# Moving the multiplication of the expert gates by their GELU values from ScalarE to VectorE

## The chip, the cores and the metric

The kernel runs on one core of one Trainium2 chip. The metric is the device time in microseconds (us). The engines are named PE (TensorE), ACT (ScalarE), DVE (VectorE), POOL (GpSimd) and SP (SyncE).

## The reference

A two-layer decoder trunk on 256 positions of width 1024, all in float32. Layer 0 mixes the positions with an S5 state-space layer and a GLU; layer 1 with dilated-window attention (three groups of 16 heads each). Each mixer is followed by a product-key layer of single-neuron experts (PEER): for each position, 8 heads choose 16 of 16,384 experts each, so 128 rows of 1024 numbers are fetched from `u_tab` and 128 from `v_tab`.

```python
def chunk_fn(args):
    hc, ic, gc = args                       # 128 positions, 128 experts each
    act = jnp.einsum('cd,ckd->ck', hc, u_tab[ic])
    return jnp.einsum('ck,ckd->cd', gc * jax.nn.gelu(act), v_tab[ic])
```

The product `gc * gelu(act)` is what the change is about.

## The kernel before

The 256 positions are two chunks of 128. There are four PEER phases: layer 0 chunk 0, layer 0 chunk 1, layer 1 chunk 0, layer 1 chunk 1. A phase has 128 steps. In a step POOL gathers, by an indirect DMA, one row of 2048 floats (u and v of an expert) into each of the 128 partitions, 1 MB in all (the partitions hold four experts of each of 32 positions: `QUAD` = 4, `TG` = 32). The rows land in a ring of 8 slots (`RING`), and POOL may refill a slot once PE is done with it (semaphore `v_pe`).

The work behind the gathers goes in pairs of steps, 64 pairs to a phase. For each pair u:

1. DVE writes `S[:, u % 2]`, a 128x64 tile: a fixed 0/1 pattern times the softmax gates of the pair (L851, semaphore `gated`). It needs PE to be done with pair u - 2, since S has two buffers.
2. DVE takes the dot products of the u rows with the hidden state, one instruction per step with an accumulator read behind it (L856). After the second it signals `dots_ready`.
3. ACT applies the GELU to the two dot products (L646, `gelu_ready`), and multiplies each half of S by its value with two copies with a scale (L651, `s_ready`).
4. PE multiplies S with the v rows: eight matmul records per pair (L383), accumulated over the phase in two PSUM banks, and signals `v_pe`.

Each engine has one list of instructions and works it off in order. On every engine the pairs of a phase are laid by hand between the work of the next chunk or layer: `g.at(phase, n)` issues that engine's part of all pairs up to number n. So the gathers of a phase run beside the S5 stage, projections, attention and top-k that come next, and each such stage is tied to pair numbers (`S5_AT`, `GLU_AT`, `QKV_AT`, `HEADS_AT`, `WO_AT`).

What stands between the pairs:

- Top-k of the experts, in four quarters, each of four parts on DVE (`best_of_halves`, `sum_pairs`, `best_of_sums`, `find_experts`), with one pair ahead of each part, in the last phase three. After the fourth part ACT's `gate_quarter` copies the chosen indices and gates into `lay`: 16 small copies (L698), a cast (L701). It also takes an exp, so the table for GELU is loaded again afterwards. Quarter 0 is done at the end of the phase ahead, quarters 1 to 3 at the start of their own.
- The S5 stage (chunk 1 of layer 0 with gathers beside it): eight rounds; in each DVE rotates (L957 to L963), runs eight scans (L972) and four products, with one pair ahead of the scans and three between the products and the next rotation.
- Layer 1: a norm, whose square root is ACT's (L669) with a table load of its own; 18 projections with weights in two buffers of 2 MB (L414, loaded by SP), with RoPE on DVE; then 16 heads in two halves: scores on PE (L537), mask and maximum on DVE (L1139), exp and a copy of the transposed result on ACT (L737, L745), values on PE (L562). Chunk 0 has one key block and a pair per two heads, chunk 1 two key blocks and a pair per head.
- At a phase's end DVE adds the result to X, and PE and ACT spread the next chunk's hidden state over the partitions (L399, L664).

Of the kernel before, what the change touches and what calls it, by code (L numbers as in the profile page):

```python
# [29 lines left out]
ALU = mybir.AluOpType  # L30
ACT = mybir.ActivationFunctionType
AX = mybir.AxisListType

P = 128
# [20 lines left out]
TG = P // QUAD  # L55
# [32 lines left out]
def build(nc, x, gains, lam, b_in, c_out, d_skip, w_glu, w_qkv, w_o, w_q, keys, experts, consts,  # L88
          masks, out):
    ctx = ExitStack()  # L90
    with ctx:
        def sb(name, shape, dt=F32):
            return ctx.enter_context(nc.sbuf_tensor(name, shape, dt))

        def sem(name):
            return ctx.enter_context(nc.semaphore(name))
# [16 lines left out]
        gelus = sb("gelus", [P, 2, 2])  # L113
        S = sb("S", [P, 2, 2, TG])
# [28 lines left out]
        def spread(ap, axis, shape):  # L143
            return ap.unsqueeze(axis).to_broadcast(shape)
# [95 lines left out]
        gelu_ready = sem("gelu_ready")  # L240
        gated = sem("gated")
        s_ready = sem("s_ready")
# [389 lines left out]
        def _(act):  # L632
# [7 lines left out]
            def slot(s):  # L640

                u, second = divmod(s, 2)
                if not second:
                    return
                act.wait_ge(dots_ready, u + 1)
                act.activation(gelus[:, u % 2, :], dots[:, u % 2, :],  # L646
                               ACT.Gelu_apprx_tanh).then_inc(gelu_ready, 1)
                act.wait_ge(gated, u + 1)
                act.wait_ge(gelu_ready, u + 1)
                for i in range(2):  # L650
                    last = act.activation(S[:, u % 2, i, :], S[:, u % 2, i, :], ACT.Copy,  # L651
                                          scale=gelus[:, u % 2, i:i + 1])
                last.then_inc(s_ready, 1)

            g = Gather(slot)

            def spread_h(phase):
# [173 lines left out]
        def _(v):  # L831
# [7 lines left out]
            def slot(s):  # L839

                u, second = divmod(s, 2)
                phase, at = divmod(s, STEPS)
                n, j = divmod(at, QUAD)
                c, b, i = phase % NC, u % 2, s % RING
                if not second:
                    if at % QSTEPS == 0:
                        v.wait_ge(idx_ready, QUARTERS * phase + at // QSTEPS + 1)
                    if u >= 2:
                        v.wait_ge(v_pe, u - 1)
                    shape = [P, 2, TG]  # L850
                    v.tensor_tensor(S[:, b], spread(own, 1, shape),  # L851
                                    spread(lay[:, c, 1, j:j + 2, n], 2, shape), ALU.mult).then_inc(gated, 1)
                if n == 0:
                    v.wait_ge(hrep_ready, 2 * QUAD * phase + 2 * j + 2)
                v.wait_ge(landed[i], 16 * (s // RING + 1))
                last = v.tensor_tensor_reduce(ring[:, i, 0:D], ring[:, i, 0:D], Hrep[:, j, :],  # L856
                                              1.0, 0.0, ALU.mult, ALU.add, dots[:, b, second:second + 1])
                if not second:
                    return
                last.then_inc(dots_ready, 1)  # L860

            g = Gather(slot)

            def peer_end(phase):
# [410 lines left out]
```

## Time and profile before

| | |
|---|---|
| time, median of 3 runs | 1896.66 us (1895.19 to 1904.93) |
| profiled execution, its own time | 1895.19 us |
| its span, first to last instruction | 1893.4 us |
| PE / DVE / POOL / ACT busy | 70% / 63% / 32% / 27% of the span |
| gathers (POOL's queue) | 536.9 MB, 70.0% of 16 DMA engines' span |
| weights and the rest (SP's queue) | 147.26 MB, 18.8% |
| HBM rate over the span | 361 GB/s |
| mean granted PE clock | 0.838 of full speed |

The profile is one execution. Busy shares are means over stages that have different limits; a stage has to be read by itself, by the windows view and the timeline. An engine's idle time costs nothing where another engine or the DMA engines are full. In a row of the timeline the first number is the start in us from the span's begin and the second the length of one instruction, or of a run of equal ones; the words in brackets give the idle time ahead of it and what ended it.

### The profile page before, as it was taken

How to read it: one execution, taken by the hardware profiler on the slowest of the kernel's cores; microseconds unless marked ns; L12 is line 12 of the kernel's file. 1: busy time of each engine (PE TensorE's matmuls, PEld its weight loads, DVE VectorE, ACT ScalarE, POOL GpSimd, SP SyncE). 2: the span in 40 equal slices, each digit the busy share in tenths (PEclk: the TensorE clock that was granted, in tenths of full speed). 3: DMA queues.
4: the chain of work that ended last, by engine and by line, in shares of the span. 5: the costliest groups of instructions: out<-in, count | busy, mean ns of one | idle time of the engine just before them, and what ended most of it. 6: DMA issues, size and time to landing. Idle time of an engine off the chain costs nothing.

```text
span 1893.4 us, 17103 instructions
## 1 busy us (share of the span) xinstructions
PE 1316.2 (70%) x5696; PEld 549.2 (29%) x5696; DVE 1188.5 (63%) x2986; ACT 508.8 (27%) x1410; POOL 598.1 (32%) x519
## 2 busy tenths in 40 slices
PE   1569444556696697898787659979988886555454
PEld 1237101112271233433344113344344441001000
DVE  8953988887364964434446587554454477777554
ACT  4012331111222333313312132272163131222111
POOL 0001234344323222223322422333233234444442
PEclk9888677778896898898889769999999986677877
DMA  7016989999999799799799979999999999999997
GB/s 296 1 67 242 357 316 357 380 372 382 425 424 383 307 425 423 301 424 409 297 405 422 422 276 411 426 412 380 425 409 386 421 381 367 399 408 400 422 422 292
DMA packets 88648, 685.26 MB, mean 362 GB/s; under 512 B 12144, under 2 KB 12272, under 8 KB 14320
## 3 DMA queue, kind: packets, MB, share of 16 engines
q0 software_dynamic: 73728, 536.90, 70.0%
q1 hardware_dynamic: 14832, 147.26, 18.8%
q8 instruction: 45, 0.74, 0.2%
q14 instruction: 43, 0.35, 0.0%
HBM read 683.08 MB, written 1.05 MB: 361 GB/s over the span
## 4 chain that ended last, share of the span: by engine, by line
PE 33%; DMA 29%; DVE 26%; ACT 6%; issue 4%; POOL 2%; POOLq 0%; SPq 0%; another core or an unknown queue 0%; ACTq 0%; DVEq 0%
DMA ringmem<-experts,lay 16%; PE ps L383 11%; DMA wt<-w_qkv 10%; PE ps L414 9%; DVE ringmem L856 8%; PE ps L424 4%; DVE area L972 2%; PE ps L399 2%; DMA wt<-w_o 2%; PE ps L562 2%; POOL ringmem L824 2%; ACT lay L698 2%; PE ps L537 2%; ACT S L651 1%; PE ps L548 1%
## 5 line engine op out<-in xcount | busy, mean ns | idle before, releaser
L824 POOL DMA_INDIRECT ringmem<-experts,lay x512 | 594.4, 1161 | 1269.9 <-PE ps L383 999.3
L383 PE MATMUL ps<-ringmem,S 128*32 128x512 f32 x2048 | 631.9, 778 | 426.8 <-ACT S L651 426.4
L856 DVE CUSTOM_DVE_ANT_0 ringmem<-ringmem,Hrep 128x1024 f32<-128x1024 f32 x512 | 613.6, 1222 | 195.6 <-DMA ringmem<-experts,lay 189.2
L383 PEld LDWEIGHTS ps<-ringmem,S 128*32 128x32 f32 x2048 | 115.1, 129 | 861.6 <-ACT S L651 609.4
L646 ACT ACTIVATE gelus<-dots 128x2 f32<-128x2 f32 x256 | 52.1, 204 | 854.9 <-DVE dots L856 846.1
L414 PE MATMUL ps<-wt,hT 128*128 128x512 f32 x576 | 256.2, 598 | 15.8 <-DMA wt<-w_qkv 15.8
L414 PEld LDWEIGHTS ps<-wt,hT 128*128 128x128 f32 x576 | 106.5, 190 | 166.5 <-issue 157.3
L651 ACT ACTIVATE S<-S,gelus 128x32 f32<-128x32 f32 x512 | 136.8, 314 | 23.7
L424 PE MATMUL ps<-hT,wt 128*128 128x128 f32 x1024 | 119.9, 279 | 2.4 <-DMA wt<-w_q 1.3
L424 PEld LDWEIGHTS ps<-hT,wt 128*128 128x128 f32 x1024 | 117.3, 194 | 13.0 <-DMA wt<-w_q 5.7
L851 DVE TENSOR_TENSOR S<-con,lay 128x64 f32<-128x64 f32 x256 | 56.7, 222 | 91.8 <-PE ps L383 90.4
L1124 DVE TENSOR_TENSOR area<-ps,con 128x512 f32<-128x512 f32 x24 | 16.6, 691 | 130.8 <-PE ps L414 115.8
L1139 DVE CUSTOM_DVE_ANT_0 area<-ps,area 128x384 f32<-128x384 f32 (+1 forms) x32 | 24.2, 757 | 83.3 <-PE ps L537 83.0
L414 PE MATMUL ps<-wt,gT 128*128 128x512 f32 x128 | 63.0, 649 | 12.0 <-DMA wt<-w_o 10.8
L646 ACT ACT_TABLE_LOAD x49 | 62.9, 1283 | 0.8
L698 ACT COPY lay<-sel 32x16 f32<-32x16 f32 x256 | 51.5, 201 | 42.6 <-DVE sel L1103 39.8
L972 DVE TENSOR_TENSOR_SCAN area<-zs,area 128x128 f32<-128x128 f32 x128 | 47.6, 434 | 0.6
L1039 DVE MAX8 qs<-ps 128x8 f32<-128x128 f32 x64 | 14.2, 284 | 51.2 <-PE ps L445 51.2
L470 PE MATMUL ps<-area 128*32 128x128 f32 x512 | 20.7, 306 | 36.7 <-DVE area L992 36.7
L399 PE MATMUL ps<-H,con 32*128 32x512 f32 x64 | 43.9, 961 | 3.3 <-ACT Hrep L664 3.3
L537 PE MATMUL ps<-area 64*128 64x128 f32 x288 | 43.6, 302 | 0.0
L548 PE MATMUL ps<-con,area 128*128 128x128 f32 x144 | 24.5, 301 | 27.2 <-ACT area L745 27.1
(154 smaller groups left out, 1112.1 us busy)
## 6 DMA issues: line engine op xcount, KB each, us to landing
wt<-w_qkv SPq DMA_DIRECT2D x36, 2048.0 KB, 11.7
wt<-w_q SPq DMA_DIRECT2D x16, 2048.0 KB, 12.2
wt<-w_glu SPq DMA_DIRECT2D x5, 2048.0 KB, 8.4
ringmem<-experts,lay POOLq DMA_INDIRECT x512
wt<-w_o SPq DMA_DIRECT2D x4, 2048.0 KB, 14.6
ringmem<-w_glu SPq DMA_DIRECT2D x3, 2048.0 KB, 17.3
gain<-gains SPq DMA_DIRECT2D x9, 512.0 KB
area<-keys SPq DMA_DIRECT2D x4, 1024.0 KB, 10.2
```

The costliest lines, as they stand in the source:

```text
L383: last = pe.matmul(ps[TG * t:TG * (t + 1), half, :], S[:, u % 2, i, :], ring[:, (2 * u + i) % RING, D + half * 512:D + (half + 1) * 512], ...
L399: pe.matmul(ps[:, 2 + half, :], rep[rows_j, :], H[rows_j, half * 512:(half + 1) * 512], start=True, stop=True, skip_group_check=True).then ...
L414: last = pe.matmul(ps[:, bank, :], act[:, k, :], wt[:, n % 2, k, :], start=(k == 0), stop=(k == KT - 1))
L424: last = pe.matmul(ps[:, bank, m * P:(m + 1) * P], wt[:, n % 2, k, m * P:(m + 1) * P], hT[:, k, :], start=(k == 0 and m == 0), stop=(k == ...
L537: last = pe.matmul(ps[:, 2 + at // 512, at % 512:at % 512 + P], QT[rows, gr, h // 2, :], kt, start=True, stop=True, skip_group_check=True)
L646: act.activation(gelus[:, u % 2, :], dots[:, u % 2, :], ACT.Gelu_apprx_tanh).then_inc(gelu_ready, 1)
L651: last = act.activation(S[:, u % 2, i, :], S[:, u % 2, i, :], ACT.Copy, scale=gelus[:, u % 2, i:i + 1])
L698: last = act.copy(lay[TG * r:TG * (r + 1), ph % NC, :, j, n:n + QPQ], sel[TG * j:TG * (j + 1), :, QPQ * r:QPQ * (r + 1)])
L824: pool.indirect_dma_start(ring[:, s % RING, :], None, experts[phase // NC], bass.IndirectOffsetOnAxis(ap=rows[:, phase % NC, j, n:n + 1], ...
L851: v.tensor_tensor(S[:, b], spread(own, 1, shape), spread(lay[:, c, 1, j:j + 2, n], 2, shape), ALU.mult).then_inc(gated, 1)
L856: last = v.tensor_tensor_reduce(ring[:, i, 0:D], ring[:, i, 0:D], Hrep[:, j, :], 1.0, 0.0, ALU.mult, ALU.add, dots[:, b, second:second + 1])
L972: last = v.tensor_tensor_scan(dst[:, q, :], mag[:, n:n + 1].to_broadcast([P, P]), src[:, q, :], z0[:, n:n + 1] if c else 0.0, ALU.mult, AL ...
```

## The change

ACT keeps the GELU and loses the two copies. DVE, right behind the dot products of a pair, waits for the gates of the pair (its own instruction, long done) and for ACT's GELU, and multiplies the whole S tile of 128x64 by the two values with one instruction. Buffers, semaphores, gathers and all positions of the pairs stay as they are.

```diff
@@ ACT, slot(s)
                 act.wait_ge(dots_ready, u + 1)
                 act.activation(gelus[:, u % 2, :], dots[:, u % 2, :],
                                ACT.Gelu_apprx_tanh).then_inc(gelu_ready, 1)
-                act.wait_ge(gated, u + 1)
-                act.wait_ge(gelu_ready, u + 1)
-                for i in range(2):
-                    last = act.activation(S[:, u % 2, i, :], S[:, u % 2, i, :], ACT.Copy,
-                                          scale=gelus[:, u % 2, i:i + 1])
-                last.then_inc(s_ready, 1)
@@ DVE, slot(s)
                 last.then_inc(dots_ready, 1)
+                v.wait_ge(gated, u + 1)
+                v.wait_ge(gelu_ready, u + 1)
+                v.tensor_tensor(S[:, b], S[:, b], spread(gelus[:, b, :], 2, [P, 2, TG]),
+                                ALU.mult).then_inc(s_ready, 1)
```

## Rows read from the trace of the kernel before

**Rows 1.** Page, part 4: what the chain that ended last consists of.

```profile
PE 33%; DMA 29%; DVE 26%; ACT 6%; issue 4%; POOL 2%; POOLq 0%; SPq 0%; another core or an unknown queue 0%; ACTq 0%; DVEq 0%
```

**Rows 2.** Windows: stretch; busy PE, PEld, DVE, ACT, POOL; clock, DMA share, GB/s.

```profile
193.00:276.00 83.00, 36.95 (x104) 7.54 (x104) 80.49 (x266) 30.15 (x100) 27.86 (x24) 0.69 0.90 351
...
285.00:455.00 170.00, 89.69 (x572) 24.46 (x572) 150.08 (x298) 24.26 (x97) 70.47 (x59) 0.73 0.94 374
...
606.00:645.00 39.00, 18.61 (x58) 4.15 (x59) 35.96 (x128) 14.13 (x42) 10.27 (x10) 0.65 0.67 250
...
650.00:722.00 72.00, 68.27 (x198) 26.52 (x197) 51.31 (x143) 20.85 (x67) 17.06 (x15) 1.00 1.01 423
...
1800.00:1850.00 50.00, 28.40 (x82) 4.63 (x80) 26.29 (x51) 7.36 (x30) 22.91 (x21) 0.76 1.01 421
```

**Rows 3.** Page, part 5: group, busy us, mean ns, idle before, releaser.

```profile
L824 POOL DMA_INDIRECT ringmem<-experts,lay x512 | 594.4, 1161 | 1269.9 <-PE ps L383 999.3
...
L651 ACT ACTIVATE S<-S,gelus 128x32 f32<-128x32 f32 x512 | 136.8, 314 | 23.7
```

**Rows 4.** Timeline, pairs of an S5 round: start, length, operation, idle before.

```profile
316.72 0.08 DVE L856 DVE_READ_ACCUMULATOR2_ANT dots<- 128x1 f32 x1
...
316.83 0.20 ACT L646 ACTIVATE gelus<-dots 128x2 f32<-128x2 f32 x1 [7.30 <-DVE dots L856]
...
317.71 5.41 PE L383 MATMUL ps<-ringmem,S 128*32 128x512 f32 x16 [4.50 <-ACT S L651]
...
321.39 0.23 DVE L851 TENSOR_TENSOR S<-con,lay 128x64 f32<-128x64 f32 x1 [2.17 <-PE ps L383]
...
321.54 1.22 DVE L856 CUSTOM_DVE_ANT_0 ringmem<-ringmem,Hrep 128x1024 f32<-128x1024 f32 x1
...
323.91 0.69 DVE L957 TENSOR_TENSOR area<-area,ps 128x512 f32<-128x512 f32 x1
```

**Rows 5.** Timeline, a gate quarter and the pair beside it.

```profile
219.17 3.39 ACT L698 COPY lay<-sel 32x16 f32<-32x16 f32 x16 [3.21 <-DVE sel L1103]
...
221.47 0.08 DVE L856 DVE_READ_ACCUMULATOR2_ANT dots<- 128x1 f32 x1
...
222.83 1.28 ACT L646 ACT_TABLE_LOAD   x1
...
224.12 0.20 ACT L646 ACTIVATE gelus<-dots 128x2 f32<-128x2 f32 x1
```

**Rows 6.** Timeline, first pair at 195; last row: DVE's wait, 193 to 287.

```profile
195.75 0.08 DVE L856 DVE_READ_ACCUMULATOR2_ANT dots<- 128x1 f32 x1
...
197.79 0.20 ACT L646 ACTIVATE gelus<-dots 128x2 f32<-128x2 f32 x1
...
DVE S L851 <- PE ps L383: 4.7, 1, 4.7
```

**Rows 7.** Timeline, start of layer 1's first phase.

```profile
606.66 1.28 ACT L669 ACT_TABLE_LOAD   x1
...
635.31 0.89 DVE L1039 MAX8 qs<-ps 128x8 f32<-128x128 f32 x4
...
638.49 0.23 DVE L851 TENSOR_TENSOR S<-con,lay 128x64 f32<-128x64 f32 x1
...
638.83 5.61 PE L383 MATMUL ps<-ringmem,S 128*32 128x512 f32 x16 [8.09 <-ACT S L651]
```

**Rows 8.** Timeline, end of the third phase.

```profile
1531.12 0.08 DVE L856 DVE_READ_ACCUMULATOR2_ANT dots<- 128x1 f32 x1
...
1533.44 0.21 ACT L646 ACTIVATE gelus<-dots 128x2 f32<-128x2 f32 x1
```

**Rows 9.** Timeline, a round of attention with two key blocks.

```profile
1270.49 0.08 DVE L856 DVE_READ_ACCUMULATOR2_ANT dots<- 128x1 f32 x1
...
1271.21 0.20 ACT L646 ACTIVATE gelus<-dots 128x2 f32<-128x2 f32 x1
...
1273.75 0.96 DVE L1139 CUSTOM_DVE_ANT_0 area<-ps,area 128x768 f32<-128x768 f32 x1 [3.17 <-PE ps L537]
```

## The prediction

> **What bounds the kernel now.** I read the page's chain of work first, because it says whether one engine holds the end: PE, DMA and DVE share it, a third, 29% and 26% [rows 1]. No single average decides, so the windows view came next, stretch by stretch. It shows two kinds. In most stretches the 16 DMA engines are full: share 1.01 at 421 to 423 GB/s, with DVE busy 51.31 of 72 us in a projection stretch and 26.29 of 50 us near the end. In three others DVE is the full one: 80.49 of 83 us while the top-k of three quarters runs between pairs, 150.08 of 170 us in the S5 stage of the second half, 35.96 of 39 us at the start of a layer-1 phase, there with the DMA engines at 0.67 [rows 2]. That last stretch comes twice, again at 1097. Then I followed single pairs (two gathered experts' rows) in the timeline, since the edit sits on the hand-over from DVE to ACT to PE.
>
> **What the edit removes.** 512 ACT copies of 314 ns, 136.8 us of ACT [rows 3]. ACT is busy for only 27% of the span and is the full engine in no stretch of [rows 2], so its own time is worth nothing. What may be worth something is the shorter chain per pair. Before, in an ordinary pair, the last dot is read at 316.72, the gelu starts 0.11 later and is done at 317.03, two copies follow, PE starts at 317.71 [rows 4].
>
> **What it adds, and its price.** One multiply on DVE, 128x64, per pair. The nearest row is the masking multiply that makes S, of the same 128x64 and also with a spread operand: 0.23 us, and DVE's next instruction starts 0.15 after it [rows 4]. The new one starts about 0.04 after the gelu's end (my estimate from the hand-over the other way in the same rows, dots finished at 316.80, gelu started at 316.83), so at 317.07, and S is ready at 317.30. PE starts at about 317.34 in place of 317.71: **0.37 us sooner per pair**. Bounds of the multiply: 0.15 us (it only delays the next issue) and 0.61 us (the price of two copies, as if it were no cheaper than on ACT); I take 0.22.
>
> DVE pays for this. It used to go on at 316.72; now it stands until 317.07 and issues its next instruction at 317.22. **0.50 us per pair**, two thirds of it waiting. And the wait is for ACT in program order: whatever ACT does ahead of its gelu now holds DVE, and behind DVE's wait stand its next dots, the top-k parts, rotations, ropes and masks, which PE and ACT in turn wait for. No DMA is issued by DVE, but PE's release of ring slots (which POOL's gathers wait for) and of weight buffers (SP's queue) comes later where S or PE comes later.
>
> The worst thing ahead of a gelu is a gate quarter, 16 of them in the run. ACT copies 16 pieces for 3.39 us, casts, then loads the gelu table for 1.28 us; the gelu starts at 224.12, while DVE had this pair's dots at 221.47 and went on at once [rows 5]. Now it goes on at 224.51, **3.04 us** later. The load now stands in DVE's way. The row has the gelu 1.29 us after the load's start. The Trainium skill (ScalarE: Activation LUTs, What ACT_TABLE_LOAD costs) states about 1380 ns more of drain behind each load, about 2.66 us for a switch; by it each gate would hold DVE some 1.4 us longer than I count. The trace does not agree: there is no such gap behind the load, and the measured start decides.
>
> Now the stretches, one by one.
>
> *Top-k of three quarters, 193 to 276.* DVE is the path, twelve pairs. Pair 1: dots read at 195.75, but ACT first copies hT and loads its table, so gelu starts at 197.79 [rows 6]; DVE goes on at 198.18, 2.4 us later. Nine ordinary pairs: 9 x 0.50 = 4.5. Two gates: 2 x 3.04 = 6.1. The third gate is free: there DVE already waits 4.7 us behind the gate's pair for PE. Sum **+13.0**; bounds 6 (if half is regained by pairs that wait for PE) and 16.
>
> *S5 stage, 285 to 455.* Eight rounds with four pairs each. One pair stands before the scans: +0.50, exposed. Two follow the scans, B and C; after them DVE waits 2.17 us for PE to finish B [rows 4], which swallows their 1.0 us. That wait ends 0.37 earlier, because B reached PE earlier; then D costs its 0.50 before the rotation at 323.91. Per round 0.50 - 0.37 + 0.50 = 0.63, eight rounds **+5.0**; bounds 0 and 16 (8 x 4 x 0.50).
>
> *Start of layer 1's two phases, 606 and 1097.* ACT's table load for the square root that DVE needs begins at 606.66, behind the copies [rows 7]; it comes 0.63 us sooner. Three ordinary pairs give back 1.5. Then the gate: before, DVE did best-of-halves (635.31 on) and the next pair (638.49 on) while ACT worked, and PE ran both pairs from 638.83 to 644.45, then the first projection [rows 7]. Now DVE starts best-of-halves at 638.33, the next pair at 641.51, its S is there at 644.51, PE's slot of 1.84 us ends at 646.4: +1.95. Together +2.9 for each, **+5.8**; bounds 2 and 10. The projections behind it are a chain of weights and PE at full DMA, and start that much later.
>
> *End of the third phase, 1512 to 1551.* DVE is the path between PE's scores and the gate. Two ordinary pairs 1.0; in a third ACT sits in a copy that waits for PE, dots at 1531.12, gelu at 1533.44 [rows 8], 2.7. Then the gate's pair reaches PE 0.37 sooner, and so does the last one behind it. **+2.9**, bounds 0 and 5.
>
> *The rest.* The same end of the first two phases lies in full DMA stretches, where DVE waits for data: 0, upper bound +6 (2 x 3). Gates 2 and 3 of both layer-1 phases lie in projections, where DVE has 20 us free in 72 [rows 2]: 0. Attention with two key blocks: dots read at 1270.49, gelu at 1271.21, DVE's next mask only at 1273.75 after 3.17 us idle [rows 9]; 1.1 us of new work fits: 0. In the last phase with full DMA, 0.50 us in 5 per pair fits: 0. Where PE waits for S and DVE is free (last pairs of phases, the first attention, the step into the GLU) some six links of 0.37 are won: **-2.0**, bounds -8 and 0.
>
> Sum: 13.0 + 5.0 + 5.8 + 2.9 - 2.0 = **+24.7 us**. The profiled execution took 1895.19 us, 1.5 us below the median 1896.66: 1895.2 + 24.7 = about **1920 us**.
>
> **Rivals.**
> *Absorbed.* DVE is idle 37% of the span and DMA full in most stretches, so the stall only fills idle time and the gains cancel it: 1890 to 1906, about 1897. Against it: 80.49 of 83 us [rows 2] leaves 2.5 us for 13. It would take S5 and top-k stretches that recover at PE waits I have not counted.
> *Faster: the ring is a latency loop.* POOL waits 999 us for PE in all [rows 3]. If a lap of eight slots (four pairs) is set by landing, dots, gelu, S and PE in a row, each lap is 0.37 shorter: 64 x 0.37 = 24 us, 1871 us. It decides where DMA is not full and DVE is free. Against it: 421 GB/s and a share of 1.01 at the end [rows 2], the same rate as in the fullest stretches, so an earlier issue only queues longer. The Trainium skill (ScalarE: Activation LUTs, Rules for kernel authors) has it that multiplies and adds belong on VectorE rather than ScalarE; by that rule the move gains, and the single operations agree (0.23 us against two of 0.314), but the rule prices the operation and not the wait in front of it.
> *Much slower: masks come late in attention.* If DVE's wait for ACT (exp, copy and table load ahead of each gelu) pushes the next mask, each of 24 pairs in the attention stages exposes 1.1 us: +26 more, 1946 us. It decides only if the 3.17 us of idle time [rows 9] is really under 1.1.
> *It does nothing at all* is excluded: the ACT copies go and a DVE instruction is added in every pair.
>
> **Chances.** My forecast (+12 to +38, slower) 0.70, much slower 0.08, absorbed 0.15, faster 0.07. A change of 0.5%, about what a measurement of this kernel can tell from none, is 9.5 us round 1896.66, so slower means over 1906. Of my own case a few hundredths fall under that; faster 0.07, same 0.15, slower 0.78. The range runs from 1902, inside the absorbed case, to 1936; the sum of the upper bounds (16 + 16 + 10 + 5 + 6) would be 1948, all at once unlikely.
>
> **What the profile after would show.** ACT busy down by about 137 us, DVE up by 256 x 0.22 = 56 us. A new wait of DVE for ACT's gelus of 256 x 0.35 = 90 us plus some 40 us at gates and table loads. The top-k stretch at 193 13 us longer, each S5 round 0.6 us longer, each layer-1 start 3 us longer; attention rounds of two key blocks as long as now, with DVE's idle time ahead of the mask down from 3.17 to about 2; the last phase's rate still 421 GB/s. PE's start after the gelu's end 0.3 instead of 0.7. I am wrong if the DVE-full stretches keep their length (absorbed), if the last phase's rate rises (latency loop), or if attention rounds grow.

## The result and the profile after

The changed kernel takes 1925.78 us (median of 4, 1919.47 to 1930.08) against 1895.93 us of the kernel before measured beside it. The ratio is 1.0153, 95% interval 1.0119 to 1.0186: **slower by 29 us, with an interval of 23 to 35 us**. The forecast was 1920 us, with 1902 to 1936 as its range. The execution that was profiled took 1913.54 us (span 1911.8). It is shorter than the twelve other executions of the changed kernel (1919.01 to 1933.72 us), and its mean granted PE clock, 0.836 of full speed, is the highest of them (0.816 to 0.834). The profiled one of before lies near its median. So the two profiles differ by 18 us only.

The page after, its part 4 (shares of the chain) and the groups that the change touches (columns as in part 5). L857 is the new multiply, L818 the gathers (L824 before), L845 the mask (L851 before).

```profile
PE 37%; DMA 26%; DVE 26%; ACT 5%; issue 4%; POOL 1%; DVEq 0%; SPq 0%; POOLq 0%
...
L818 POOL DMA_INDIRECT ringmem<-experts,lay x512 | 593.4, 1159 | 1288.5 <-PE ps L383 1014.2
...
L857 DVE TENSOR_TENSOR S<-S,gelus 128x64 f32<-128x64 f32 x256 | 57.6, 225 | 182.9 <-ACT gelus L646 182.9
...
L845 DVE TENSOR_TENSOR S<-con,lay 128x64 f32<-128x64 f32 x256 | 56.7, 221 | 31.1 <-PE ps L383 29.6
```

The reader sees the exchange in one line: 256 multiplies of 225 ns, 57.6 us, and 182.9 us in which DVE stood idle ahead of them for ACT's gelu. The 136.8 us of copies [rows 3] are gone. POOL waits 1014.2 us for PE, 999.3 before, in a span that is 18 us longer: an earlier S did not shorten that wait.

One ordinary pair in an S5 round of the changed kernel (timeline; start, length, operation, idle before), which answers to [rows 4]:

```profile
334.03 0.08 DVE L850 DVE_READ_ACCUMULATOR2_ANT dots<- 128x1 f32 x1
334.14 0.20 ACT L646 ACTIVATE gelus<-dots 128x2 f32<-128x2 f32 x1 [8.52 <-DVE dots L850]
334.45 0.22 DVE L857 TENSOR_TENSOR S<-S,gelus 128x64 f32<-128x64 f32 x1 [0.34 <-ACT gelus L646]
334.59 0.22 DVE L845 TENSOR_TENSOR S<-con,lay 128x64 f32<-128x64 f32 x1
334.73 4.91 PE L383 MATMUL ps<-ringmem,S 128*32 128x512 f32 x16 [5.10 <-DVE S L857]
...
338.18 0.23 DVE L845 TENSOR_TENSOR S<-con,lay 128x64 f32<-128x64 f32 x1 [0.52 <-PE ps L383]
...
341.18 0.68 DVE L955 TENSOR_TENSOR area<-area,ps 128x512 f32<-128x512 f32 x1
```

DVE's next instruction starts at 334.59 and not at 334.03: 0.56 us per pair. PE starts 0.70 us after the last read of the dots, before 0.99 [rows 4]: 0.29 us sooner. DVE's wait for PE ahead of D's mask has shrunk from 2.17 to 0.52 us; it swallowed the cost of pairs B and C.

Behind a gate quarter (ACT's copies, DVE's dots, the table load, the gelu, the multiply, DVE's next instruction), which answers to [rows 5]:

```profile
225.27 3.40 ACT L692 COPY lay<-sel 32x16 f32<-32x16 f32 x16 [4.39 <-DVE sel L1101]
...
227.58 0.08 DVE L850 DVE_READ_ACCUMULATOR2_ANT dots<- 128x1 f32 x1
...
228.93 1.28 ACT L646 ACT_TABLE_LOAD   x1
230.23 0.20 ACT L646 ACTIVATE gelus<-dots 128x2 f32<-128x2 f32 x1
...
230.53 0.23 DVE L857 TENSOR_TENSOR S<-S,gelus 128x64 f32<-128x64 f32 x1 [2.87 <-ACT gelus L646]
230.68 0.88 DVE L1037 MAX8 qs<-ps 128x8 f32<-128x128 f32 x4
```

230.68 - 227.58 = 3.10 us, where 3.04 was forecast. The first pair, answering to [rows 6], waits 2.26 us:

```profile
197.70 0.09 DVE L850 DVE_READ_ACCUMULATOR2_ANT dots<- 128x1 f32 x1
...
199.74 0.20 ACT L646 ACTIVATE gelus<-dots 128x2 f32<-128x2 f32 x1
200.05 0.22 DVE L857 TENSOR_TENSOR S<-S,gelus 128x64 f32<-128x64 f32 x1 [2.26 <-ACT gelus L646]
```

The start of layer 1's first phase, answering to [rows 7]: the root's table load right behind the gelu, the gate's pair, then best-of-halves only after it, the next pair, and PE's slot for that:

```profile
624.47 0.21 ACT L646 ACTIVATE gelus<-dots 128x2 f32<-128x2 f32 x1
624.70 1.28 ACT L663 ACT_TABLE_LOAD   x1
...
657.97 0.23 DVE L857 TENSOR_TENSOR S<-S,gelus 128x64 f32<-128x64 f32 x1 [2.87 <-ACT gelus L646]
658.11 0.89 DVE L1037 MAX8 qs<-ps 128x8 f32<-128x128 f32 x4
...
661.29 0.22 DVE L845 TENSOR_TENSOR S<-con,lay 128x64 f32<-128x64 f32 x1
...
664.43 2.65 PE L383 MATMUL ps<-ringmem,S 128*32 128x512 f32 x8 [2.55 <-DVE S L857]
```

Attention with two key blocks, answering to [rows 9]: DVE idles 2.01 us ahead of its mask (3.17 before), and the round did not grow.

```profile
1286.38 0.08 DVE L850 DVE_READ_ACCUMULATOR2_ANT dots<- 128x1 f32 x1
...
1287.10 0.20 ACT L646 ACTIVATE gelus<-dots 128x2 f32<-128x2 f32 x1
...
1287.41 0.22 DVE L857 TENSOR_TENSOR S<-S,gelus 128x64 f32<-128x64 f32 x1 [0.94 <-ACT gelus L646]
...
1289.64 0.96 DVE L1137 CUSTOM_DVE_ANT_0 area<-ps,area 128x768 f32<-128x768 f32 x1 [2.01 <-PE ps L537]
```

The windows view after, columns as in [rows 2]: the top-k stretch, S5, the start of layer 1's first phase, a projection stretch, the last phase.

```profile
195.00:291.00 96.00, 43.13 (x104) 8.07 (x104) 80.61 (x273) 23.26 (x74) 25.79 (x24) 0.57 0.83 306
300.00:476.00 176.00, 92.56 (x574) 24.42 (x572) 157.82 (x329) 8.27 (x37) 68.07 (x60) 0.70 0.91 365
625.00:668.00 43.00, 20.70 (x57) 4.34 (x58) 36.69 (x134) 10.62 (x29) 10.49 (x11) 0.66 0.70 264
...
670.00:742.00 72.00, 70.23 (x202) 27.67 (x202) 54.48 (x161) 17.11 (x54) 17.09 (x15) 1.00 1.00 414
1800.00:1850.00 50.00, 28.29 (x80) 4.67 (x80) 27.94 (x59) 1.92 (x10) 23.34 (x21) 0.76 1.01 422
```

In its window of the top-k stretch DVE now works 80.6 of 96 us, before 80.5 of 83: it is no longer the full engine, it is the waiting one. The last phase still runs at 422 GB/s, so an earlier S bought nothing there.

Since every pair has one gelu, the starts of these in the timelines cut each run into the same pieces. In us, from one profile each (the last three columns are kernels of the experiments below):

| from the gelu of | to that of | before | change | change again | multiply by DVE in the first 46 pairs only | wait only |
|---|---|---|---|---|---|---|
| pair 1, phase 0 | pair 15 (top-k) | 84.9 | 98.2 | 98.3 | 98.2 | 96.2 |
| pair 15 | pair 47 (S5) | 178.5 | 184.2 | 190.0 | 193.4 | 183.9 |
| pair 47 | pair 1, phase 1 | 144.6 | 142.3 | 140.5 | 141.3 | 142.3 |
| pair 1, phase 1 | pair 9 | 60.9 | 66.4 | 66.5 | 60.6 | 66.5 |
| pair 9 | pair 1, phase 2 | 430.5 | 418.7 | 421.0 | 427.3 | 424.2 |
| pair 1, phase 2 | pair 9 | 60.9 | 66.4 | 66.4 | 60.6 | 66.2 |
| pair 9 | pair 57 | 339.9 | 336.4 | 335.7 | 340.6 | 336.9 |
| pair 57 | pair 1, phase 3 | 64.2 | 67.3 | 66.2 | 66.2 | 66.3 |
| pair 1, phase 3 | pair 64 | 319.2 | 320.5 | 321.1 | 319.2 | 316.8 |

A piece of a single profile can move by some us without an edit in it. The kernel in which DVE multiplies in the first 46 pairs only is the kernel before from there on, and yet it has 141.3 for 144.6, 427.3 for 430.5 and 66.2 for 64.2.

### The profile page after: what moved, and what is told of

It is laid out like the page before. It is cut to its first block, busy times and chain, and to the rows that moved or that the text cites. A ratio compares the mean times of both kernels' runs of the same rounds, so it can differ in the third digit from the quotient of the medians.

```text
span 1911.8 us, 16847 instructions
## 1 busy us (share of the span) xinstructions
PE 1322.5 (69%) x5696; PEld 548.2 (29%) x5696; DVE 1244.5 (65%) x3242; ACT 372.8 (20%) x898; POOL 597.1 (31%) x519
## 4 chain that ended last, share of the span: by engine, by line
PE 37%; DMA 26%; DVE 26%; ACT 5%; issue 4%; POOL 1%; DVEq 0%; SPq 0%; POOLq 0%
DMA ringmem<-experts,lay 17%; PE ps L383 12%; PE ps L414 11%; DVE ringmem L850 7%; PE ps L424 5%; DMA wt<-w_qkv 5%; DVE area L970 2%; PE ps L399 2%; DMA wt<-w_q 2%; PE ps L537 2%; ACT lay L692 2%; DMA wt<-w_o 2%; PE ps L562 2%; POOL ringmem L818 1%; PE ps L548 1%
## 5 line engine op out<-in xcount | busy, mean ns | idle before, releaser
L818 POOL DMA_INDIRECT ringmem<-experts,lay x512 | 593.4, 1159 | 1288.5 <-PE ps L383 1014.2
L383 PE MATMUL ps<-ringmem,S 128*32 128x512 f32 x2048 | 642.1, 772 | 441.9 <-DVE S L857 441.8
L857 DVE TENSOR_TENSOR S<-S,gelus 128x64 f32<-128x64 f32 x256 | 57.6, 225 | 182.9 <-ACT gelus L646 182.9
L845 DVE TENSOR_TENSOR S<-con,lay 128x64 f32<-128x64 f32 x256 | 56.7, 221 | 31.1 <-PE ps L383 29.6
```

The costliest lines, as they stand in the source:

```text
L383: last = pe.matmul(ps[TG * t:TG * (t + 1), half, :], S[:, u % 2, i, :], ring[:, (2 * u + i) % RING, D + half * 512:D + (half + 1) * 512], ...
L818: pool.indirect_dma_start(ring[:, s % RING, :], None, experts[phase // NC], bass.IndirectOffsetOnAxis(ap=rows[:, phase % NC, j, n:n + 1], ...
L845: v.tensor_tensor(S[:, b], spread(own, 1, shape), spread(lay[:, c, 1, j:j + 2, n], 2, shape), ALU.mult).then_inc(gated, 1)
L857: v.tensor_tensor(S[:, b], S[:, b], spread(gelus[:, b, :], 2, [P, 2, TG]), ALU.mult).then_inc(s_ready, 1)
```

## The experiments

All ratios are to the kernel before, run on the same chip, five rounds each; us are the ratio's distance from 1 times its median there (1894.6 to 1897.8). The fences show the lines of an edit that matter; its other lines are left out.

**The wait alone.** It computes what the kernel before does.

```diff
                 last.then_inc(dots_ready, 1)
+                v.wait_ge(gelu_ready, u + 1)
```

> The kernel before with one wait added: behind the second dot of each pair DVE waits for ACT's gelu, and does nothing with it; ACT's two copies stay. If the wait is what costs (my theory), the time goes up by about as much as the whole change did, +22 to +30 us, since the shorter chain is not there to give anything back: about 11 us in the top-k stretch at 193, 5 to 6 in S5, 3 at each start of a layer-1 phase, 3 at the end of the third phase. If the cost is the multiply's own time on DVE (rival), this kernel stands within 5 us of the kernel before.

Measured: 1.0108 (1.0087 to 1.0128), +20.5 us (16.5 to 24.3), a little under the expected 22. No instruction was added to DVE's work, and 71 to 78% of the loss is there (of 29.0 or 26.4 us, the two measurements of the change). Its granted clock, 0.822 to 0.836, is that of the kernel before beside it (0.821 to 0.839), so this loss is not a lower mean clock. The table has it at the same places as the change: 96.2 in the top-k piece, 66.5 and 66.2 at the starts of layer 1's phases. In the pieces outside the DVE-full stretches (142.3, 424.2, 336.9 and 316.8) it is nowhere longer than before, though no shorter chain pays for the waits there.

**The multiply alone.** An extra multiply into a scratch tile, ACT's copies kept.

```diff
+                if u >= 2:
+                    v.wait_ge(scratch_done, u - 1)
+                v.tensor_tensor(S2nd[:, b], spread(own, 1, [P, 2, TG]), spread(gsame[:, b, :], 2, [P, 2, TG]),
+                                ALU.mult).then_inc(scratch_done, 1)
```

> The kernel before with one 128x64 multiply added on DVE behind each pair's second dot, into a scratch tile and without any wait for ACT; ACT's two copies stay. My theory: only its issue time of 0.15 to 0.22 us counts, and only in the DVE-full stretches, some 33 pairs: +5 to +7 us, in the profile 2 to 3 us in the top-k stretch at 193. Rival (the multiply is the cost): +20 us or more.

Measured: 1.0034 (1.0019 to 1.0049), +6.5 us (3.6 to 9.3), as expected. The groups view shows the same operation at the same price with no wait ahead of it (columns as in part 5):

```profile
L866 DVE TENSOR_TENSOR S2nd<-con,gsame 128x64 f32<-128x64 f32 x256 | 56.1, 219 | 0.0
```

The rival that the multiply's own time is the cost falls: 56 us of new DVE work cost 6.5 us, and most of the loss needs none of it. The wait alone and the multiply alone sum to 27.0 us, as much as the change costs.

**Where the loss sits.** A constant list says for each pair whether DVE multiplies behind a wait or ACT copies, with a semaphore for each; phase and k are those of the pair.

```diff
+                if ON_DVE[u]:
+                    v.wait_ge(gated, u + 1)
+                    v.wait_ge(gelu_ready, u + 1)
+                    v.tensor_tensor(S[:, b], S[:, b], spread(gelus[:, b, :], 2, [P, 2, TG]),
+                                    ALU.mult).then_inc(s_ready, 1)
```

First with `phase == 0 and k < 46`:

> DVE multiplies (with its wait for the gelu) in the first 46 pairs of the first phase only, which lie beside top-k and S5 where DVE is full; all 210 other pairs go by ACT's copies as before. My theory: +18 us (13 in top-k, 5 in S5), with 18% of the pairs most of the loss. Rival (the cost is spread evenly over the pairs): 18% of about 30 us, +5 us.

Measured: 1.0107 (1.0086 to 1.0128), +20.3 us (16.3 to 24.3). 18% of the pairs carry some three quarters of the loss. Then all pairs but these and the other DVE-full ones:

```diff
+    return not (phase == 0 and k < 46 or phase in (1, 2) and k < 6 or phase == 2 and k >= 57)
```

> The complement: DVE multiplies in all pairs but those of the DVE-full stretches (first 46 pairs of the first phase, first 6 of the second and third, last 7 of the third). My theory: the stalls lie in idle time and the chain is 0.37 us shorter per pair, so -8 to +1 us against the kernel before. Rival (cost spread evenly): 75% of about 30 us, +22 us. A second rival (the profiled gain of 10 us between the second and the third phase's start was chance): +2 to +6.

Measured: 0.9994 (0.9977 to 1.0010), -1.1 us: 191 of 256 pairs change nothing, though DVE waited 129.5 us for the gelus in them. The stalls lie in idle time, or what little they cost is paid by the shorter chain; this kernel does not part the two. Then the remaining 19 pairs:

```diff
+    return phase in (1, 2) and k < 6 or phase == 2 and k >= 57
```

> DVE multiplies in the 19 pairs only that neither of the two complementary kernels had on DVE: the first 6 of the second and of the third phase and the last 7 of the third. My theory: 2.9 + 2.9 + 2.9 us by my sum, +7 to +11 us; with the +20 and the -1 of the two others that gives the +29 of the whole change. Rival (the parts are not additive, the two others left out nothing of weight): +0 to +3.

Measured: 1.0027 (1.0013 to 1.0041), +5.1 us (2.5 to 7.8), below the 7 to 11 expected. The three parts sum to 24.3 us.

**The change again**, to compare that sum in one group of runs:

> The changed kernel again, on the chip and beside the runs of the kernel before that the two other versions of this group share. The parts measured so far sum to 20.3 - 1.1 + 5.1 = 24 us. My theory (the parts add up, and the first measurement of +29 us lay high within its interval of 23 to 35): +23 to +28 us. Rival (all pairs together cost more than the parts): +29 to +33.

Measured: 1.0139 (1.0114 to 1.0165), +26.4 us (21.6 to 31.3). The parts add up within the uncertainty.

**ACT keeps the pairs at which it is late.** The list now leaves out 16 pairs: the first, and the one behind each of the 15 gates.

```diff
+    return u not in (0, 4, 8, 12, 59, 68, 72, 76, 116, 132, 136, 140, 189, 202, 214, 226)
```

> The changed kernel, but for 16 of 256 pairs (the one behind each of 15 gate quarters, and the first, all of which find ACT late with its gelu) ACT makes the two copies as before and DVE doesn't wait. My theory: DVE's long waits at gates are worth 2.4 + 6.1 us in the top-k stretch and about 2 + 2 + 2 us at the starts of the layer-1 phases and the end of the third, so about half of the loss goes: +12 to +17 us against the kernel before, where the whole change has +29. Rival (each pair's ordinary 0.5 us makes up the loss): 16 pairs less change nothing, +26 to +30.

Measured: 1.0086 (1.0067 to 1.0105), +16.3 us (12.7 to 19.9); 6% of the pairs, all but the first with a gelu behind 16 copies and a table load, made 10 to 13 us of the 26 to 29. The top-k piece takes 89.8 us, 4.9 above before: nine ordinary pairs at 0.56 are 5.0.

**The multiply where DVE has other work to do first.** DVE's multiply of a pair comes behind the first step of the next top-k part (at a gate that part's whole work), behind the first scans or the first steps of the rotation in S5, or behind the next pair's mask. `flush` issues what is pending.

```diff
+            def flush():
+                while pending:
+                    u = pending.pop(0)
+                    b = u % 2
+                    v.wait_ge(gated, u + 1)
+                    v.wait_ge(gelu_ready, u + 1)
+                    v.tensor_tensor(S[:, b], S[:, b], spread(gelus[:, b, :], 2, [P, 2, TG]),
+                                    ALU.mult).then_inc(s_ready, 1)
@@ best_of_sums, for one
                     last = v.max(best[:, h, 0:8], cand[:, h, :])
                 link(last)
+                flush()
```

> The changed kernel with the multiply moved behind work of DVE's own: in the top-k parts behind the first step of the next part (at a gate behind the whole first step of best-of-halves), in S5 behind the scans or the first step of the rotation, and between two pairs behind the next pair's mask. Everywhere else at once. If the waiting is the cost and not the multiply (my theory), DVE's wait for the gelus falls from 183 us to under 110 us and the time to +3 to +12 us against the kernel before, about what the multiply alone costs (+6.5). Rival (S comes later for PE, and PE's slots set the pace as much as DVE): +15 us or more.

Measured: 0.9999 (0.9985 to 1.0013), no change, better than the 3 to 12 us expected. The whole loss goes with the same instructions, one of them elsewhere in DVE's list. Its wait for the gelus (DVE's view of waits: total us, times, longest):

```profile
DVE S L867 <- ACT gelus L646: 112.9, 176, 7.0
```

112.9 us are left where the changed kernel has 182.9, a few us more than expected. In the first 46 pairs, where DVE is full, they fell from 25.1 to 5.9 us. The 6.5 us of the multiply alone did not show up either. What pays for them was not separated, and the clock is one candidate: the granted clock was 0.840 to 0.851 in the twelve executions of this kernel and 0.820 to 0.838 in those of the kernel before beside it. Nor is every stretch cured. Cut as in the table, this kernel's profile has 87.0 us in the top-k piece (84.9 before) and 61.1 and 61.0 at the starts of layer 1's phases (60.9), but 186.0 in S5 (178.5), and wins the rest back elsewhere.

**The other way round.** ACT makes the mask too, with two more scaled copies and the wait for PE; DVE has the dots only.

```diff
...
+                if u >= 2:
+                    act.wait_ge(v_pe, u - 1)
+                for i in range(2):
+                    act.activation(S[:, u % 2, i, :], own, ACT.Copy,
+                                   scale=lay[:, phase % NC, 1, j + i, n:n + 1]).then_inc(gated, 1)
                 act.wait_ge(dots_ready, u + 1)
@@ DVE
-                    if u >= 2:
-                        v.wait_ge(v_pe, u - 1)
-                    v.tensor_tensor(S[:, b], spread(own, 1, shape),
-                                    spread(lay[:, c, 1, j:j + 2, n], 2, shape), ALU.mult).then_inc(gated, 1)
+                    if u >= 2:
+                        v.wait_ge(gelu_ready, u - 1)
```

> The opposite direction, from the kernel before: ACT also makes the mask of S (two more copies with a scale, ahead of the gelu, waiting for PE's release), DVE only the dots; DVE then waits for a gelu two pairs back instead of for PE. If the 128x64 operations on DVE cost what the multiply alone did (my theory), this kernel is 4 to 10 us faster than the kernel before. Rival: ACT comes late more often (four copies, 1.3 us, per pair) and S with it, 0 to +10 us.

Measured: 1886.36 us, 0.9940 (0.9921 to 0.9958), **11 us faster than the kernel before** (8 to 15), a little more than the 4 to 10 expected, and the fastest of the kernels here. It takes an operation off DVE, and also DVE's wait for PE ahead of the mask. Which of them pays, the next kernel asks: the kernel before with four buffers for S, dots and gelus in place of two.

```diff
-                    if u >= 2:
-                        v.wait_ge(v_pe, u - 1)
+                    if u >= 4:
+                        v.wait_ge(v_pe, u - 3)
```

> The kernel before with four buffers in place of two for S, the dots and the gelus, so that DVE's mask waits for PE's pair four back and not two back; nothing else. It tells apart where the 11 us of the version with the mask on ACT come from. If from DVE's saved operation (my theory): this kernel gains little, 0 to -4 us, as DVE's wait for PE in S5 only gives way to the wait for PE's matmuls ahead of the rotation. If from DVE no longer waiting for PE (rival): -7 to -11 us.

Measured: 0.9973 (0.9956 to 0.9990), -5.1 us (8.3 to 1.9), between the two. Both seem to pay, about half each; the intervals don't tell more. The gain does not lie in S5: with DVE's wait ahead of the mask gone, DVE idles ahead of the rotation, where before it idled 16.0 us ahead of the mask. These are its waits there in the S5 piece, with the mask on ACT and then with four buffers (for these the profile names no releaser, hence "issue"):

```profile
DVE area L963 <- issue: 26.6, 8, 4.8
...
DVE area L957 <- issue: 23.5, 8, 4.4
```

The S5 piece is even longer in both profiles, 184.8 and 187.9 us for 178.5. The top-k piece (81.1 and 80.1 for 84.9) and the last phase (315.0 and 314.9 for 319.2) are shorter.

**Mask on ACT and multiply on DVE**, in two forms: outside the DVE-full stretches only (the list of the 191 pairs, with ACT's two copies for the others), and everywhere, deferred as above.

```diff
+                if ON_DVE[u]:
+                    v.wait_ge(gated, 2 * (u + 1))
+                    v.wait_ge(gelu_ready, u + 1)
+                    v.tensor_tensor(S[:, b], S[:, b], spread(gelus[:, b, :], 2, [P, 2, TG]),
+                                    ALU.mult).then_inc(s_ready, 1)
```

> ACT makes the mask in all pairs; the multiply goes on DVE outside the DVE-full stretches (with its wait) and on ACT inside them. If the saved DVE time in the full stretches is all that counts (my theory), it equals the version with mask and multiply on ACT, -8 to -12 us against the kernel before. Rival (with four copies ACT is late in attention too, and DVE's shorter step there pays): -13 to -18.

Measured: 0.9978 (0.9964 to 0.9992), -4.2 us. Both sides missed.

> ACT makes the mask, DVE the multiply in all pairs, moved behind work of its own as in the deferred version. DVE then has one 128x64 operation per pair, as in the kernel before, but ACT's release wait no longer stands on DVE. My theory: one operation swapped for another, but with the shorter chain, -3 to -8 us against the kernel before, behind mask and multiply on ACT (-11). Rival (the deferred multiply costs nothing at all on DVE, as its zero against the kernel before hints): -10 or better.

Measured: 1.0006 (0.9990 to 1.0023), no change; both sides missed again. With the mask on ACT there are two more copies ahead of the gelu for which DVE waits. DVE's waits in the first form, against 129.5 us in 187 waits for the same pairs with the mask on DVE:

```profile
DVE S L884 <- ACT gelus L667: 161.5, 188, 8.9
```

This fits the reading that the gain of the mask's move is lost where DVE waits for ACT; no run shows it by itself.

## Why the forecast held, and where it was off

*The mechanism.* The forecast said that the cost is DVE's wait in ACT's order, that it counts only where DVE is full, and that the shorter chain wins little because the gathers run at the full rate. The wait alone (+20.5), the split by pairs (+20.3, -1.1, +5.1) and the deferred multiply (0.0) show the first two. The last phase, 319.2 us before and 320.5 and 321.1 after at 422 GB/s, speaks for the third. The forecast left out PE's granted clock, which goes with a longer S5 stage and with a shorter projection stretch (below).

*The rivals.* Absorbed: true for 191 pairs and not for the 65 others. Latency loop (a gain of 24 us): falls with the rate of the last phase and with the -1.1 us of the 191 pairs. Much slower in attention: DVE's idle time there went from 3.17 to 2.01 us, and 1.16 us of new cost fitted, as forecast 1.1; the piece with these rounds, pair 9 to pair 57 of phase 2, is not longer (336.4 and 335.7 for 339.9).

*The terms.* Price of an ordinary pair: forecast 0.50, measured 0.56 us, because the hand-over from ACT to DVE took 0.10 and not the 0.04 that I read off the one from DVE to ACT. For the same reason PE starts 0.29 and not 0.37 sooner. A gate's pair 3.10 for 3.04. All waits for a gelu together were forecast as 90 + 40 = 130 us and measured as 182.9. The 208 ordinary ones are 70.6 us of that. The 16 behind a gate or at the first pair are 38.2, which the 40 stood for. The 32 others, 74.1 us, the forecast had not counted, among them 5.2, 5.0 and 4.9 us at the first pairs of the other three phases. Of all 182.9 us 51.8 lie in the DVE-full stretches. Table load and gelu stay 1.30 apart (228.93 to 230.23), so the longer switch that the Trainium skill states (ScalarE: Activation LUTs, What ACT_TABLE_LOAD costs) does not appear here either.

Top-k stretch: forecast 13.0, measured 13.3 and 13.4. Starts of layer 1's phases: forecast 2.9 each. The table has 5.5 up to the ninth pair, but that counts a second gate's stall which the projections then take back: up to the seventeenth pair it is 3.7 and 3.6 in the first of them and 3.3 and 3.2 in the second. End of the third phase: forecast 2.9; the piece is 3.1 and 2.0 longer, but by 2.0 also in the kernel that has no edit there, so the profiles do not show this term. The 19 pairs of these last places together, forecast 8.7, measured 5.1 by their own kernel.

**The S5 term was mis-sized**, inside its bounds of 0 and 16: forecast 5.0. The piece takes 178.5 us before and 178.5 and 179.5 in the two kernels of the experiments that keep this stretch as it was; with the multiply on DVE it took 184.2, 190.0, 190.9 and 193.4, so +6 to +15. That B and C are swallowed by the wait for PE held: over the piece DVE's wait ahead of the mask fell from 16.0 to 5.5 us, by 1.3 a round, against four pairs of 0.56. This gives 0.93 a round, 7.4 us, and in the shortest piece some 2 us less, as other waits of DVE in it fell from 3.3 to 1.1. The step that failed is that PE is ready with the matmuls for the rotation. DVE's waits for it there, in the pieces of 184.2, 190.0, 190.9 and 193.4 us (total us, times, longest):

```profile
DVE area L955 <- PE ps L457: 0.8, 2, 0.4
...
DVE area L955 <- PE ps L457: 3.7, 5, 0.7
...
DVE area L976 <- PE ps L469: 4.4, 6, 0.8
...
DVE area L976 <- PE ps L469: 7.2, 8, 1.4
```

The piece grows with the number of rounds in which DVE has to wait there, 2, 5, 6 and 8 of 8. The round of the kernel with DVE's multiply in the first 46 pairs (timeline; L395 are the pair's matmuls, L469 those for the rotation, L976 its first step):

```profile
337.52 6.30 PE L395 MATMUL ps<-ringmem,S 128*32 128x512 f32 x16 [5.09 <-DVE S L878]
...
343.75 0.73 PE L469 MATMUL ps<-hT,area 32*128 32x128 f32 x16
...
345.01 0.69 DVE L976 TENSOR_TENSOR area<-area,ps 128x512 f32<-128x512 f32 x1 [0.74 <-PE ps L469]
```

PE takes 6.30 us for the same 16 matmul records that took it 4.91 in the changed kernel's profile above, and DVE then waits 0.74 us more ahead of the rotation. The windows view of these two slots (first the changed kernel's; columns as in [rows 2]) has the granted clock at 0.69 in the short one and at 0.54, so almost all of it at the lower level (1.2 and not 2.4 GHz), in the long one.

```profile
334.73:339.64 4.91, 4.91 (x20) 1.00 (x20) 4.05 (x10) 0.20 (x1) 1.22 (x1) 0.69 0.92 389
...
337.52:343.82 6.30, 6.30 (x20) 1.19 (x20) 5.11 (x11) 0.28 (x2) 2.08 (x2) 0.54 0.61 259
```

In all four kernels the rounds in which DVE waits have a slot of 5.95 us or more, and those in which it doesn't one of at most 5.97. So in S5 PE's slot sets part of the round, and its length goes with PE's clock. Why the clock rises within the slot in one round and not in the next stays open. Nor does a longer S5 piece always mean a slower kernel: it is 186.0, 184.8 and 187.9 us in three kernels that are as fast as the kernel before or faster. The wait alone (183.9) and the multiply alone (184.7) each lengthen it by 5 to 6 us already. That the two profiles of the change (1913.54 and 1915.76 us) lie under its medians may have to do with the clock too: each has the highest mean clock among its kernel's executions in its group.

*The gains elsewhere*: forecast -2.0; the kernel with the 191 pairs measured -1.1 (-4.4 to +1.9). Yet between the seventeenth pair of phase 1 and the start of phase 2 the changed kernel's profile won 10 us and its repetition 7.6. The multiply in that place is not the reason: the kernel with DVE's multiply in the 191 pairs, which include it, has 362.9 us there, before 363.6. The wait-only kernel wins there as well (359.0), without any shorter chain. A late start is not enough either: the multiply-only kernel enters phase 1 8 us late and has 363.1. What differs is PE's time. The windows view of this stretch, before and after:

```profile
733.72:1097.29 363.57, 287.40 (x1144) 131.54 (x1144) 167.21 (x391) 100.43 (x259) 109.80 (x98) 0.85 0.94 386
...
756.04:1109.58 353.54, 279.15 (x1144) 128.75 (x1144) 177.62 (x439) 75.10 (x162) 115.48 (x99) 0.88 0.96 395
```

The same 1144 PE records take 8 us less at a mean clock of 0.88 for 0.85. Why the clock was higher there stays open.

*Luck.* By their own kernels the first 46 pairs were forecast at 18.0 and measured at 20.3 us, the 19 pairs at 8.7 and 5.1, the rest at -2.0 and -1.1. The first is too small and the second too large, and they offset each other. That is luck in the sum: 24.7 forecast, 26.4 and 29.0 measured.

## What to carry to other kernels

An operation that moves to an engine brings the wait for its operands with it. Price the move by the time from that engine's last free moment to its next instruction (0.56 us here) and not by the operation (0.22 us), and look at what the other engine may have ahead of the operand in its own list (16 copies and a table load, 3.1 us). Here it cost only in stretches where the waiting engine is the full one; there, put work of that engine's own between the request and the use (+0.0 us here), or take an operation off that engine (the mask moved to ACT, 11 us faster).

## What was not expected of the hardware

The hand-over is not the same both ways here. From ACT's end to DVE's start it takes 0.10 us in each of the changed kernel's 256 pairs (0.101 to 0.104); in the pair shown it is 334.34 to 334.45. From DVE's end to ACT's start it takes 0.03 us wherever ACT stood idle for the dots (334.11 to 334.14). As the mask's row before showed already, a 128x64 operation holds up DVE's next instruction for 0.14 us (334.45 to 334.59) and not for the 0.22 us of its row.

PE's granted clock made the same work longer in one stage and shorter in another. The 16 matmul records of two pairs took 4.91 us at a mean of 0.69 and 6.30 us at 0.54 in S5.
